# Output projection of a hybrid decoder step: residual slices in two buffers, recurrent halves of two groups first, norm sums behind the first up unit

## The chip, the cores and the metric

The kernel runs on one core of one Trainium2 chip. The metric is the device time of one launch in microseconds (us). The engines of a core work side by side and meet only at semaphores: TensorE (PE) multiplies and transposes, VectorE (DVE), ScalarE (ACT) and GpSimd (POOL) do elementwise work, and SyncE (SP) issues most of the transfers (DMA). Each engine takes its instructions in order.

## The reference

One layer of a decoder for one prompt of 1024 tokens with 16 meta tokens ahead of it, and for 8 running sequences of 4 tokens each. All is float32. Around the change it computes this:

```python
h = h + jnp.concatenate([y_a, y_b], axis=-1) @ w_out      # output projection and residual
u = jax.nn.relu(rmsnorm(h, norm_ffn) @ w_up)              # norm over 1024 features
h = h + (u * u) @ w_down
```

y_a is the result of a short gated convolution (512 channels), y_b that of a gated delta rule with a state that is carried from chunk to chunk (4 heads of 128). The model width is 1024 and the FFN is 4096 wide. New convolution and recurrent states are outputs too.

## The kernel before, in words

Tokens lie along the free dimension, features along the partitions. The 1056 columns that the output projection needs (32 of the running sequences, then 1024 of the prompt) are cut into three groups, KEPT_GROUPS, of 288, 384 and 384 columns. Each product in float32 is made of three fast matmuls: high x high, high x low and low x high parts of weights and data (lines 1342 to 1344). A group of one tile is eight k-steps, 24 matmuls. The first four k-steps read ya (ya_high, ya_low), the last four yb.

Stage 1 makes 28 tiles of 128 features of the input projection (N_IN = 28) with the convolution, the gates and the recurrence woven in. Stage 2, which the change touches, is the output projection: 8 tiles, called items f = 0 to 7 here (N_OUT = 8, weight tile N_IN + f), three groups each. Stage 3 is the FFN: 8 blocks, each with 4 up tiles; a unit is one group of one up tile. Its down part runs as sums of products of half-size blocks.

The parts of stage 2, by engine:

- SP loads the weight tile n into one of two raw buffers when the split of tile n - 2 is done (load, L591), and a residual slice f, 128 feature columns of x for all tokens, 512 KB (slice_x, L619 and L620). The first slice has a buffer of its own, xs0; all others go to xs. slice_x(1) waits for ya_low, slice_x(f) for 3f turned groups (x_slice_t), which is the last group of slice f - 1. The order on SP is written out by hand: load N_IN+3, then the recurrent state's output, slice 1, load N_IN+4, slice 2, load N_IN+5, and so on; slices 6 and 7 follow the last load. The FFN's loads (L729) come behind them.
- ACT rounds a weight tile to its high part (L983), copies a turned slice into hT (keep_slice, L1254), and makes the high part of the normed rows (hg_high, L1260). POOL makes the weights' low part (L775). In the FFN these are L1279 and L907.
- PE turns the slice of a group (turn_slice, L1748; the bank alternates between 6 and 7) and runs the group's matmuls (dense_part). turn_slice of the m-th group, m = 3f + g, waits for the slice and, from m = 2 on, for h_sq to reach m - 1, the squares of the group two before. In item 0 the order within a group is yb first, then ya, since ya comes late; group 1's yb half comes after group 0 is whole. The last recurrent tile's transposes (round_part(NT, 4), L1574) follow group 1, and group 2's yb half is put off into item 1.
- DVE adds bank and residual into hT (L2416), squares (L2420 in item 0, L2424 after), sums the squares in hsq (L2425) and makes hg_low (L2427). For item 0 it has the last recurrent tile between group 0 and group 1: yb_full (L2262) and yb_low (L2253).

At the end of stage 2 PE sums hsq over the partitions with a matrix of ones (L1801), three groups, in banks 6, 7 and 6 again. DVE turns the sums into means (L2441, rstd_mid), ACT takes the root (L1272), and DVE the reciprocal (L2444). The norm's factor is applied to the rows that come out of the up matmuls (L2452), so that these can start without it. On ACT the root stands ahead of the split of up tile 1, 2 and 3. PE's first up tile starts behind the ones-matmuls and waits once for all of hg_low.

The names that the prediction uses: x_slice_t counts turned groups, h_sq groups whose squares are summed, w_low weight tiles that are split, ya_low_s and yb_low_s tiles of ya and yb that are split.

Of the kernel before, what the change touches and what calls it, by code (L numbers as in the profile page):

```python
# [13 lines left out]
P = 128  # L14
D = 1024
KT = D // P
SEQ, META, NSEQ, LSEQ = 1024, 16, 8, 4
NH = 4
# [6 lines left out]
NT = 1 + SEQ // P  # L25
# [17 lines left out]
N_IN = len(IN_TILES)  # L43
N_OUT = D // P
# [49 lines left out]
def build(nc, x_prompt, x_sample, state_conv_a, state_conv_qkv, state_ssm, meta_tokens, norm_mix, w_in,  # L94
# [4 lines left out]
    with ctx:  # L99
# [264 lines left out]
        def up_unit(b, i, m):  # L364
            return (PER_UP + (PER_UP + PER_DOWN) * (b - 1) if b else 0) + 3 * i + m
# [29 lines left out]
        def unit_bank(u):  # L395
            return ps[UNIT_BANKS[u][0]]
# [179 lines left out]
        def _(sp):  # L576
# [33 lines left out]
            def slice_x(f):  # L610

                if f == 0:
                    sp.wait_ge(w_made, NT)
                elif f == 1:
                    sp.wait_ge(ya_low_s, NH)
                else:
                    sp.wait_ge(x_slice_t, 3 * f)
                cols, dst = slice(P * f, P * f + P), xs if f else xs0
                sp.dma_start(dst[0:NS, 0, :], xs_v[:, cols]).then_inc(x_slice[f % 2], 16)  # L619
                sp.dma_start(dst[:, 1:NT, :], xp_v[:, :, cols]).then_inc(x_slice[f % 2], 16)  # L620

# [90 lines left out]
            for n in range(N_IN + 3, N_MIX):  # L712
                if n == N_IN + 4:
                    sp.wait_ge(s_kept, NT)
                    sp.dma_start(new_ssm_prompt.rearrange("l b h d e -> d (l b h) e"), h3(S[:, :])).then_inc(s_out, 16)
                if n > N_IN + 3:
                    slice_x(n - N_IN - 3)
                load(n)
            for f in range(N_MIX - N_IN - 3, N_OUT):
                slice_x(f)  # L720

            def load_item(n, b, i, down):
# [612 lines left out]
        def _(pe):  # L1335
# [398 lines left out]
            def turn_slice(f, g):  # L1734

                m = 3 * f + g
                if m == 0:
                    pe.wait_ge(w_kept, NT)
                if m == 1:
                    pe.wait_ge(vn_kept, NT)  # L1740
                    pe.wait_ge(last_kept, N_LAST)
                pe.wait_ge(x_slice[f % 2], 32 * (f // 2 + 1))
                if m >= 2:
                    pe.wait_ge(h_sq, m - 1)
                for t in GTILES[g]:
                    o, c = kept_cols(t)
                    o -= KEPT_GROUPS[g][0]
                    ins = pe.transpose(ps[6 + m % 2][:, o:o + c],  # L1748
                                       (xs if f else xs0)[0:c, t, :], eye[0:c, 0:c])
                ins.then_inc(x_slice_t, 1)  # L1750

            def bank_free(f, g):
# [9 lines left out]
                    pe.wait_ge(acc_read_dve, dve_reads_to(N_IN + f - 2) + g + 1)  # L1762

            pe.wait_ge(w_low, N_IN + 1)
            for g in range(3):
                bank_free(0, g)
                if g < 2:
                    pe.wait_ge(yb_low_s, GTILES[g][-1] + 1)
                    dense_part(N_IN, g, mixed, range(NH, KT), first=NH, last=NH - 1)
                    if g == 0:  # L1770
                        pe.wait_ge(ya_low_s, NH)
                    dense_part(N_IN, g, mixed, range(NH), first=NH, last=NH - 1)
                else:
                    dense_part(N_IN, g, mixed, range(NH))
                turn_slice(0, g)
                if g == 1:
                    round_part(NT, 4)
            pe.wait_ge(w_low, N_IN + 2)
            bank_free(1, 0)
            dense_part(N_IN + 1, 0, mixed, range(KT - 1))  # L1780
# [11 lines left out]
                    bank_free(f, g)  # L1792
                    dense_part(N_IN + f, g, mixed, range(KT))

            pe.wait_ge(h_sq, 3 * N_OUT)
            for g, (c0, w) in enumerate(KEPT_GROUPS):
                if g == 0:
                    pe.wait_ge(x_slice_kept, 3 * N_OUT)
                if g == 2:
                    pe.wait_ge(rstd_mid, 1)  # L1800
                pe.matmul(ps[6 + g % 2][:, 0:w], one[:, 0:1].to_broadcast([P, P]), hsq[:, c0:c0 + w], start=True,  # L1801
                          stop=True).then_inc(h_sum, 1)


            def up(b, i):
                n, half = up_item(b, i), up_half(b, i) % 2
                pe.wait_ge(w_low, splits_before(n + 1))
                if b == 0 and i == 0:
                    pe.wait_ge(hg_low_s, 3 * N_OUT)
                for m, (c0, w) in enumerate(KEPT_GROUPS):  # L1810
                    u = up_unit(b, i, m)
                    bank = unit_bank(u)
                    if u in (6, 7):
                        pe.wait_ge(rstd_mid, 3)
                    else:
                        pe.wait_ge(acc_read_dve, banks_read_before(u))
                    for k in range(KT):
                        pe.matmul(bank[:, 0:w], w_h[half][:, k, :], hg_h[:, k, c0:c0 + w], start=(k == 0), stop=False)  # L1818
                        pe.matmul(bank[:, 0:w], w_h[half][:, k, :], hg_l[:, k, c0:c0 + w], start=False, stop=False)  # L1819
                        ins = pe.matmul(bank[:, 0:w], w_l[half][:, k, :], hg_h[:, k, c0:c0 + w], start=False, stop=(k == KT - 1))  # L1820
                    ins.then_inc(acc_done, 1)

            def product(b, pair, x):

# [745 lines left out]
```

## Time and profile before

| | before |
|---|---|
| median of 3 runs | 1372.61 us (1370.79 to 1376.86) |
| profiled execution | 1372.78 us |
| its span, first to last instruction | 1371.0 us |
| PE busy | 1330.6 us, 97% |
| DVE busy | 826.4 us, 60% |
| POOL busy | 537.0 us, 39% |
| ACT busy | 414.2 us, 30% |
| output projection and norm sums on PE | about 531 to 645 us |

Times in the trace count from the first instruction of the span. A view of the timeline gives start, length, engine, line, operation, tiles (out<-in), shapes and count, and in brackets how long the engine stood idle before and what released it. "Issue" as releaser means that the profile names none. A PE instruction's end is modelled; matmuls overlap, so their starts are the safer reading. L numbers are lines of the kernel.

### The profile page before, as it was taken

Reading aid. Unit: us, or ns where it says so; the run is one execution under the profiler, and the core shown is the slowest. Engines: PE = TensorE matmul, PEld = TensorE weight load, DVE = VectorE, ACT = ScalarE, POOL = GpSimd, SP = SyncE. Lnnn points to the kernel's source line nnn. Section 1 sums busy time; section 2 is a strip of 40 time slices with the busy share of each in tenths; the row PEclk is TensorE's granted clock in tenths of the full one; section 3 lists DMA queues with packets and bytes.
Section 4 is the critical chain, followed back from the end, with each engine's and each line's share of the span. In section 5 each row is a group of like instructions: output and inputs, shape, how many; then the busy total and the mean of one; then the engine's idle time right before and its main releaser. Section 6 shows DMA issues by size and latency. Waiting matters only on the chain.

```text
span 1371.0 us, 22591 instructions
## 1 busy us (share of the span) xinstructions
PE 1330.6 (97%) x9089; PEld 1298.5 (95%) x9089; DVE 826.4 (60%) x1376; ACT 414.2 (30%) x812; POOL 537.0 (39%) x550
## 2 busy tenths in 40 slices
PE   6999999899999999999999999999999999999997
PEld 4899999799999999998999999999999999999997
DVE  5466689523554536545675666756756567566855
ACT  6566552111222222323022222222322223222312
POOL 2322123211212111212247467476574565746811
PEclk9999999999999999999999999999999999999999
DMA  6123552643322222222111201212111121110213
GB/s 188 37 68 102 144 156 97 155 133 80 93 78 77 64 69 71 78 64 63 46 47 47 62 32 47 62 32 64 46 47 50 44 61 33 56 53 32 78 39 119
DMA packets 161850, 99.88 MB, mean 73 GB/s; under 512 B 19639, under 2 KB 156371, under 8 KB 161746
## 3 DMA queue, kind: packets, MB, share of 16 engines
q1 hardware_dynamic: 137216, 85.31, 21.4%
q10 hardware_dynamic: 24530, 13.13, 3.6%
q8 instruction: 72, 1.18, 0.4%
q14 instruction: 32, 0.26, 0.1%
HBM read 77.62 MB, written 20.80 MB: 72 GB/s over the span
## 4 chain that ended last, share of the span: by engine, by line
PE 85%; DVE 7%; DMA 2%; ACT 2%; issue 2%; POOL 1%; SPq 1%; DVEq 0%; ACTq 0%; POOLq 0%
PE banks L1818 9%; PE banks L1820 9%; PE banks L1819 9%; PE banks L1342 8%; PE banks L1344 8%; PE banks L1343 8%; PE banks L1835 7%; PE banks L1836 7%; PE banks L1834 7%; DVE inverse L2138 2%; DVE outer L2136 2%; PE banks L1850 1%; PE banks L1515 1%; PE banks L1851 1%; PE banks L1852 1%
## 5 line engine op out<-in xcount | busy, mean ns | idle before, releaser
L1818 PE MATMUL banks<-hg_high,w_high 128*128 128x384 f32 (+1 forms) x768 | 249.5, 325 | 0.5 <-POOL w_low L907 0.5
L1820 PE MATMUL banks<-hg_high,w_low 128*128 128x384 f32 (+1 forms) x768 | 247.6, 322 | 0.0
L1819 PE MATMUL banks<-hg_low,w_high 128*128 128x384 f32 (+1 forms) x768 | 247.3, 322 | 0.0
L2473 DVE TENSOR_TENSOR hT<-hT,banks 128x528 f32<-128x528 f32 x280 | 189.5, 702 | 84.3 <-PE banks L1836 74.6
L1342 PE MATMUL banks<-xn_high,w_high 128*128 128x384 f32 (+1 forms) x672 | 228.6, 340 | 0.1
L1344 PE MATMUL banks<-xn_high,w_low 128*128 128x384 f32 (+1 forms) x672 | 220.5, 328 | 0.0
L1343 PE MATMUL banks<-xn_low,w_high 128*128 128x384 f32 (+1 forms) x672 | 220.2, 328 | 0.0
L775 POOL TENSOR_TENSOR w_low<-w_raw,w_high 128x1024 fp32r<-128x1024 f32 x37 | 90.5, 2447 | 271.6 <-ACT w_high L983 271.6
L1818 PEld LDWEIGHTS banks<-hg_high,w_high 128*128 128x128 f32 x768 | 144.2, 188 | 2.5 <-POOL w_low L907 2.3
L1819 PEld LDWEIGHTS banks<-hg_low,w_high 128*128 128x128 f32 x768 | 144.3, 188 | 0.1
L1820 PEld LDWEIGHTS banks<-hg_high,w_low 128*128 128x128 f32 x768 | 144.2, 188 | 0.0
L1342 PEld LDWEIGHTS banks<-xn_high,w_high 128*128 128x128 f32 x672 | 128.8, 192 | 2.0 <-DVE xn_low L1914 0.6
L926 POOL TENSOR_TENSOR w_low<-w_pair,w_high 128x256 fp32r<-128x256 f32 x140 | 104.1, 761 | 67.0 <-ACT w_high L1297 67.0
L907 POOL TENSOR_TENSOR w_low<-w_raw,w_high 128x1024 fp32r<-128x1024 f32 x31 | 79.1, 2551 | 127.9 <-ACT w_high L1279 127.9
L2452 DVE TENSOR_TENSOR u_row<-banks,h_squares 128x384 f32<-128x384 f32 (+1 forms) x96 | 50.2, 523 | 131.0 <-PE banks L1820 130.8
L1343 PEld LDWEIGHTS banks<-xn_low,w_high 128*128 128x128 f32 x672 | 128.9, 192 | 0.0
L1344 PEld LDWEIGHTS banks<-xn_high,w_low 128*128 128x128 f32 x672 | 128.2, 191 | 0.0
L1836 PE MATMUL banks<-op_high_T,w_low 128*128 128x264 f32 x448 | 127.7, 285 | 0.0
L1835 PE MATMUL banks<-op_low_T,w_high 128*128 128x264 f32 x448 | 127.7, 285 | 0.0
L1834 PE MATMUL banks<-op_high_T,w_high 128*128 128x264 f32 x448 | 127.1, 284 | 0.0
L1297 ACT ACTIVATE w_high<-w_pair 128x256 fp32r<-128x256 f32 x140 | 55.5, 415 | 177.8 <-PE banks L1820 84.5
L1836 PE MATMUL banks<-op_high_B,w_low 128*128 128x264 f32 x336 | 95.8, 285 | 0.0
(316 smaller groups left out, 2804.0 us busy)
## 6 DMA issues: line engine op xcount, KB each, us to landing
w_raw<-in_w_up SPq DMA_DIRECT2D x32, 512.0 KB, 4.1
w_pair<-in_w_down SPq DMA_DIRECT2D x32, 512.0 KB, 3.4
w_raw<-in_w_in SPq DMA_DIRECT2D x28, 512.0 KB, 4.3
w_raw<-in_w_out SPq DMA_DIRECT2D x8, 512.0 KB, 4.1
x_slice<-in_x_prompt SPq DMA_DIRECT2D x8, 512.0 KB, 4.6
out<-y_tok SPq DMA_DIRECT2D x8, 512.0 KB, 2.6
x_tok<-in_x_prompt SPq DMA_DIRECT2D x2, 1536.0 KB, 14.9
v_kept_rows<-v_feat SPq DMA_DIRECT2D x4, 536.0 KB, 3.3
```

Of the source, the lines that this page charges most:

```text
L775: pool.tensor_tensor(w_l[n % 2][:, :, :], w_raw[n % 2][:, :, :], w_h[n % 2][:, :, :].bitcast(F32), ALU.subtract).then_inc(w_low, 1)
L926: pool.tensor_tensor(set_of(w_l, b, s), set_source(n, PRODUCTS[x][0]), set_of(w_h, b, s).bitcast(F32), ALU.subtract).then_inc(w_low, 1)
L1342: pe.matmul(bank[:, 0:w], w_h[n % 2][:, k, :], hi[:, c0:c0 + w], start=(k == first), stop=False)
L1343: pe.matmul(bank[:, 0:w], w_h[n % 2][:, k, :], lo[:, c0:c0 + w], start=False, stop=False)
L1344: ins = pe.matmul(bank[:, 0:w], w_l[n % 2][:, k, :], hi[:, c0:c0 + w], start=False, stop=(k == last))
L1818: pe.matmul(bank[:, 0:w], w_h[half][:, k, :], hg_h[:, k, c0:c0 + w], start=(k == 0), stop=False)
L1819: pe.matmul(bank[:, 0:w], w_h[half][:, k, :], hg_l[:, k, c0:c0 + w], start=False, stop=False)
L1820: ins = pe.matmul(bank[:, 0:w], w_l[half][:, k, :], hg_h[:, k, c0:c0 + w], start=False, stop=(k == KT - 1))
L1834: pe.matmul(bank, high[:, j, :], op_h[name][:, j, cols], start=(j == 0), stop=False)
L1835: pe.matmul(bank, high[:, j, :], op_l[name][:, j, cols], start=False, stop=False)
L1836: ins = pe.matmul(bank, low[:, j, :], op_h[name][:, j, cols], start=False, stop=(j == FB // 2 - 1))
L2473: dve.tensor_tensor(hc, hc, both, ALU.add if sign > 0 else ALU.subtract).then_inc(acc_read_dve, 1)
```

## The change

Three things are done, and nothing is computed differently.

1. Slices alternate between xs0 (even f) and xs (odd f). SP's order moves every slice from 1 on one load ahead, and slice f from 2 on waits for 3(f - 1) turned groups.
2. In item 0 PE runs the yb half of group 0 and of group 1, then waits for ya, then the ya half of group 0, its transposes, the ya half of group 1, its transposes, the last recurrent tile's transposes, and then group 2's ya half and transposes.
3. The ones-matmuls become a function that is called behind the first up unit. The single wait for all of hg_low becomes one per group in the first three units.

```diff
-                    sp.wait_ge(x_slice_t, 3 * f)
-                cols, dst = slice(P * f, P * f + P), xs if f else xs0
+                    sp.wait_ge(x_slice_t, 3 * (f - 1))
+                cols, dst = slice(P * f, P * f + P), (xs0, xs)[f % 2]
...
-                if n > N_IN + 3:
-                    slice_x(n - N_IN - 3)
+                slice_x(n - N_IN - 2)
                 load(n)
-            for f in range(N_MIX - N_IN - 3, N_OUT):
+            for f in range(N_MIX - N_IN - 2, N_OUT):
                 slice_x(f)
...
-                                       (xs if f else xs0)[0:c, t, :], eye[0:c, 0:c])
+                                       (xs0, xs)[f % 2][0:c, t, :], eye[0:c, 0:c])
...
-            for g in range(3):
+            for g in range(2):
                 bank_free(0, g)
-                if g < 2:
-                    pe.wait_ge(yb_low_s, GTILES[g][-1] + 1)
-                    dense_part(N_IN, g, mixed, range(NH, KT), first=NH, last=NH - 1)
-                    if g == 0:
-                        pe.wait_ge(ya_low_s, NH)
-                    dense_part(N_IN, g, mixed, range(NH), first=NH, last=NH - 1)
-                else:
-                    dense_part(N_IN, g, mixed, range(NH))
+                pe.wait_ge(yb_low_s, GTILES[g][-1] + 1)
+                dense_part(N_IN, g, mixed, range(NH, KT), first=NH, last=NH - 1)
+            pe.wait_ge(ya_low_s, NH)
+            for g in range(2):
+                dense_part(N_IN, g, mixed, range(NH), first=NH, last=NH - 1)
                 turn_slice(0, g)
-                if g == 1:
-                    round_part(NT, 4)
+            round_part(NT, 4)
+            bank_free(0, 2)
+            dense_part(N_IN, 2, mixed, range(NH))
+            turn_slice(0, 2)
...
-            pe.wait_ge(h_sq, 3 * N_OUT)
-            for g, (c0, w) in enumerate(KEPT_GROUPS):
...
+            def sum_h():
+
+                pe.wait_ge(h_sq, 3 * N_OUT)
+                for g, (c0, w) in enumerate(KEPT_GROUPS):
...
-                if b == 0 and i == 0:
-                    pe.wait_ge(hg_low_s, 3 * N_OUT)
                 for m, (c0, w) in enumerate(KEPT_GROUPS):
                     u = up_unit(b, i, m)
+                    if u < 3:
+                        pe.wait_ge(hg_low_s, 3 * (N_OUT - 1) + m + 1)
...
                     ins.then_inc(acc_done, 1)
+                    if u == 0:
+                        sum_h()
```

## Rows read from the trace of the kernel before

**Rows 1.** The page's chain that ended last, shares of the span by engine.
```profile
PE 85%; DVE 7%; DMA 2%; ACT 2%; issue 2%; POOL 1%; SPq 1%; DVEq 0%; ACTq 0%; POOLq 0%
```

**Rows 2.** PE's waits, whole span: line, releaser, us in total, times, longest.
```profile
PE banks L1748 <- issue: 4.2, 6, 1.0
...
PE banks L1342 <- DVE ya_low L2093: 2.6, 1, 2.6
PE banks L1801 <- DVE h_squares L2425: 1.8, 1, 1.8
```

**Rows 3.** Busy time by stretch; columns in the first line.
```profile
core 0: us, PE busy (x) PEld busy (x) DVE busy (x) ACT busy (x) POOL busy (x), PEclk, DMA share, GB/s
531.00:560.00 29.00, 26.04 (x167) 24.99 (x166) 17.73 (x28) 9.73 (x23) 5.93 (x3) 1.00 0.26 76
...
700.00:1340.00 640.00, 637.90 (x4515) 635.80 (x4514) 417.88 (x584) 172.27 (x335) 385.25 (x395) 1.00 0.16 49
```

**Rows 4.** PE's timeline at the first transposes of items 1, 2 and 6.
```profile
550.00 0.34 PE L1344 MATMUL banks<-yb_high,w_low 128*128 128x384 f32 x1
550.27 0.61 PE L1748 MATMUL banks<-c_main,x_slice 32*128 32x32 f32 x3
...
560.54 0.34 PE L1344 MATMUL banks<-yb_high,w_low 128*128 128x384 f32 x1
561.90 0.58 PE L1748 MATMUL banks<-c_main,x_slice 32*128 32x32 f32 x3 [1.03 <-issue]
...
615.32 0.59 PE L1748 MATMUL banks<-c_main,x_slice 32*128 32x32 f32 x3 [0.23 <-issue]
```

**Rows 5.** The slice loads' line (L620, 8 transfers): from issue to landing.
```profile
DMA to landing us min/median/max: 3.9/4.6/7.2
```

**Rows 6.** PE's timeline in item 0, around the wait for ya_low.
```profile
532.70 0.29 PE L1343 MATMUL banks<-yb_low,w_high 128*128 128x288 f32 x1
532.83 0.29 PE L1344 MATMUL banks<-yb_high,w_low 128*128 128x288 f32 x1
535.70 0.40 PE L1342 MATMUL banks<-ya_high,w_high 128*128 128x288 f32 x1 [2.58 <-DVE ya_low L2093]
...
537.85 0.42 PE L1342 MATMUL banks<-yb_high,w_high 128*128 128x384 f32 x1
...
540.02 0.34 PE L1342 MATMUL banks<-ya_high,w_high 128*128 128x384 f32 x1
...
542.45 0.60 PE L1574 MATMUL banks<-c_main,o_tok 128*128 128x128 f32 x4
```

**Rows 7.** DVE's timeline: the last recurrent tile.
```profile
539.23 0.69 DVE L2247 TENSOR_TENSOR o_tok<-o_tok,fo 128x512 f32<-128x512 f32 x1
...
543.09 0.75 DVE L2262 SCALAR_TENSOR_TENSOR yb_full<-banks,gdn_norm_col,gate_tile 128x512 f32<-128x512 f32 x1 [1.68 <-PE banks L1574]
544.53 0.69 DVE L2253 TENSOR_TENSOR yb_low<-yb_full,yb_high 128x512 fp32r<-128x512 f32 x1 [0.70 <-ACT yb_high L1178]
```

**Rows 8.** Timelines of PE, DVE and POOL at the projection's end.
```profile
641.39 0.34 PE L1344 MATMUL banks<-yb_high,w_low 128*128 128x384 f32 x1
...
645.32 0.59 PE L1818 MATMUL banks<-hg_high,w_high 128*128 128x288 f32 x1
...
648.79 0.34 PE L1818 MATMUL banks<-hg_high,w_high 128*128 128x384 f32 x1
...
657.15 0.29 PE L1818 MATMUL banks<-hg_high,w_high 128*128 128x288 f32 x1
...
647.53 6.75 DVE L2444 RECIPROCAL h_squares<-h_squares 128x1056 f32<-128x1056 f32 x1 [1.16 <-ACT h_squares L1272]
...
648.52 2.41 POOL L907 TENSOR_TENSOR w_low<-w_raw,w_high 128x1024 fp32r<-128x1024 f32 x1 [14.30 <-ACT w_high L1279]
```

**Rows 9.** Timelines of DVE and POOL in items 1 and 2.
```profile
553.42 1.93 DVE L2424 TENSOR_TENSOR banks<-hT 128x288 f32<-128x288 f32 x1
...
562.10 0.55 DVE L2425 TENSOR_TENSOR h_squares<-h_squares,banks 128x384 f32<-128x384 f32 x1
...
552.61 2.42 POOL L775 TENSOR_TENSOR w_low<-w_raw,w_high 128x1024 fp32r<-128x1024 f32 x1 [13.62 <-ACT w_high L983]
```

More of the change, by code:

```diff
@@ L1793, in _ @@
                     dense_part(N_IN + f, g, mixed, range(KT))
-            pe.wait_ge(h_sq, 3 * N_OUT)
-            for g, (c0, w) in enumerate(KEPT_GROUPS):
[L1797 to L1802, printed above, removed]
+            def sum_h():
+                pe.wait_ge(h_sq, 3 * N_OUT)
+                for g, (c0, w) in enumerate(KEPT_GROUPS):
+                    if g == 0:
+                        pe.wait_ge(x_slice_kept, 3 * N_OUT)
+                    if g == 2:
+                        pe.wait_ge(rstd_mid, 1)
+                    pe.matmul(ps[6 + g % 2][:, 0:w], one[:, 0:1].to_broadcast([P, P]), hsq[:, c0:c0 + w], start=True,
+                              stop=True).then_inc(h_sum, 1)
             def up(b, i):
```

## The prediction, made before the result was known

> **What bounds the kernel now.** I read the views in this order. First the chain that ended last: 85% of it is TensorE (PE), 7% VectorE (DVE), and transfers 2% [rows 1]. So a microsecond comes off only where PE is idle or does less. Then the list of what PE waited for over the whole span: three entries lie in the output projection and at its end, namely six waits of 4.2 us in total at L1748 (the transposes of the residual slice), 2.6 us at L1342 for ya_low, and 1.8 us at L1801 (the ones-matmuls) [rows 2]. Then the busy time by stretch: behind the projection, from 700 to 1340 us, PE is busy 637.9 of 640 us, so what PE gains before that is not given back there by another engine as the kernel stands; and in the stretch that holds the 2.6 us gap the granted clock is 1.00, as in the FFN [rows 3]. Closing gaps therefore earns their length and no clock. Last the timelines around the three gaps.
>
> A caution in reading them: a matmul's shown length is 0.34 us while the next one starts about 0.17 us later, so "idle before" is counted from a late, modelled end. I count from start to start.
>
> **Part 1, slices in two buffers.** "Issue" as releaser of the waits at L1748 means that no engine is named; the code leaves the slice's transfer: one buffer (xs) serves every slice but the first, SP may load slice f only when slice f-1 has been turned, and the item's last group is all that lies between. In items 2 to 7 the first transposes come late. Item 2: last matmul of item 1 at 560.54, transposes at 561.90, a gap of 1.36 us. Item 1, whose slice had long landed: 550.00 to 550.27, a gap of 0.27 us. That is what stays [rows 4]. All six together: 4.2 us idle plus 6 x 0.34 us of modelled length is 6.24 us of gaps; less 6 x 0.27 = 1.62 us, **4.6 us** is removed [rows 2, 4].
>
> What hides the transfer then: a slice leaves one whole item earlier. An item lasts (615.32 - 561.90) / 4 = 13.4 us [rows 4]; a slice lands 3.9 to 7.2 us after its issue [rows 5]. So it lies ready over 10 us ahead. If that cover were gone, the 4.6 us would be back, no more. On SP's queue nothing changes place except slice numbers: before load N_IN+3+f there is a wait for 3f turned groups in both versions, and only the next slice goes out behind it. The exceptions are at the start. Slice 1 now stands, with its wait for ya_low, ahead of load N_IN+3, which waits for a POOL split that follows ya_high in ACT's queue anyway; and load N_IN+4 now stands behind slice 2, which waits for item 0's last transposes. The weights of a load are split more than an item (13.4 us) after it goes out, so I cost these at nothing; a shift of one whole landing (7.2 us) stays hidden.
>
> What is late next: turning group 1 of an item needs the squares of the item before summed. In item 2 that sum starts at 562.10 and takes 0.55 us [rows 9]. Without the stall the transposes of group 1 would come no earlier than 560.54 + 0.27 us plus group 0's 24 matmuls (3.5 us with a restart, from 645.32 to 648.79 [rows 8]), about 564.3 us. Slack 1.6 us.
>
> A second thing is met more often: DVE's square, which reads hT twice, took 1.93 us at 553.42 while POOL's split ran from 552.61 for 2.42 us; the sum's time beside no split is 0.55 us [rows 9]. In item 1, which had no stall, square and split met; in a later item without its stall group 0 ends up to 1.1 us nearer to the split, so they may meet in six more. The price of a meeting is some 1.4 us on DVE. It is hidden: who waits is group 2's transposes, behind group 1's 24 wide matmuls, 2 x (540.02 - 537.85) = 4.3 us [rows 6], against 0.55 + 1.93 + 0.55 = 3.0 us of DVE with the delay. I take nothing for it (rival D is what it costs if it falls elsewhere). The Trainium skill (SBUF — State Buffer, "Who interferes with whom") says that a DVE instruction with two SBUF inputs and a GpSimd instruction that reads SBUF exclude one another for a whole instruction. By that rule, the 1.93 us agree, and each of the six meetings holds the square to the split's end.
>
> **Part 2, both recurrent halves first.** PE's first half group ends its issue at 532.83 and the next matmul, which needs ya_low, starts at 535.70; a step here is 0.13 us (532.70 to 532.83), so 2.7 us are lost [rows 6]. ya_low is made by DVE behind ACT from the last input tile; nothing there waits for this group, so 535.70 stays. Into the gap goes group 1's recurrent half, 12 matmuls from 537.85 to 540.02, **2.2 us** [rows 6]. About 0.6 us remains. Its inputs (tile 5 of yb, bank 1) are long ready: the same instruction waits at 537.85 for nothing, and what it needs hangs on input tiles long done.
>
> Behind it PE runs 2.2 us ahead of DVE's chain. First meeting: the last tile's transposes, at 542.45 before and near 540.3 now, need o_tok, made at 539.23 + 0.69 = 539.92 [rows 6, 7]: 0.4 us spare. Second: yb_low, whose chain starts with yb_full at 543.09 after those transposes [rows 7]. DVE stood idle 1.68 us before that, so it can start 1.7 us earlier and no more, 0.5 us less than PE. But PE needs yb_low only before group 2's recurrent half, whose last matmul is at 550.00 [rows 4] and whose first is 11 steps of 0.17 before, at 548.1; yb_low was ready at 544.53 + 0.69 = 545.22 [rows 7], 2.9 us earlier. The short wait of item 1's second group for squares hangs on group 2's end and moves with it. Bounds: 1.7 (should PE be held to DVE's advance) to 2.2 us. I take 2.2, since the spare times cover the difference.
>
> **Part 3, ones-matmuls behind the first up unit.** The projection's last matmul issues at 641.39 [rows 8], the ones-matmuls wait for the last squares: 0.34 us of modelled length plus 1.8 us idle [rows 2], less a step of 0.17, is **2.0 us**. The first up unit now fills it: its bank is read, its weights were split an item earlier, and its new wait asks only for group 0 of the last hg_low. At its end the squares are there, so the ones-matmuls cost what they cost before, with their own short wait for the first mean. The trace shows no ones-matmul straight behind a dense group; by the restart of 0.3 us in the first up unit (3.5 us against 24 steps of 0.13 = 3.2) [rows 6, 8] it costs 0 to 0.5 us more. I take 0, since that restart is paid once either way. Part 3: 1.5 to 2.0 us.
>
> Queued behind the moved step: DVE's mean, ACT's square root, DVE's reciprocal (6.75 us) and, on ACT, the split of up tile 1, then POOL's. All begin 3.2 - 2.0 = 1.2 us later than before. POOL's split of tile 1 ended at 648.52 + 2.41 = 650.93 and would end at 652.1; PE wants it at 657.15 - 2.0 = 655.1 [rows 8]: 3.0 us spare. DVE's first up rows wait for the reciprocal, which would end near 655.5, with three of eight banks full.
>
> **Sum.** 4.6 + 2.2 + 2.0 = 8.8 us; I take 8.6, the last digits of start times being what they are. The profiled execution took 1372.78 us (span 1371.0 and 1.8 around it), 0.2 us above the median of 1372.61. So 1364.2 for an execution like it, and 1364.0 us for the median.
>
> **Rivals.**
> A. The slices' stalls are smaller in most executions than in the profiled one, since they hang on a transfer's landing, 3.9 to 7.2 us. If all six were as the shortest, 0.23 us at 615.32 [rows 4], a gap of 0.57 - 0.27 = 0.3 us each, part 1 is worth 1.8 us; with 2.2 and 1.5 that is 5.5 us: 1367.1. For it: the stalls run from 0.23 to 1.03 us. Against: the profiled time is the median's.
> B. The change doesn't do what it says for the slices: slice f still leaves late, held on SP by a load or a wait ahead of it. Part 1 is nil, 4.2 us remain: 1368.4. For it: SP waits in order. Against: the wait order is the old one, and over 10 us would have to be lost.
> C. Slower. The moved ones-matmuls hold ACT at the square root; the split of up tile 1 stands behind it, POOL's behind that, and PE stops at its second up tile. The price is one for one beyond the 3.0 us spare, and the kernel is slower than before once tile 1 is 3.0 + 8.6 = 11.6 us late; 18.5 us late makes 1379.5. For it: that queue is strict. Against: its longest instruction is 2.41 us, and POOL's split ran inside the reciprocal (648.52 within 647.53 + 6.75) without being stretched [rows 8].
> D. POOL's split holds DVE's square on the path. If it meets not group 0's square but the one that group 1's transposes wait for, a whole split of 2.42 us less the 1.6 us of slack is 0.8 us an item, 5 us in six: 1369.0. For it: the 1.93 us at 553.42. Against: in item 2 the square and sum before 562.10 ran unstretched [rows 9], and where they stand to the split is not changed. The rule behind this case is that of the Trainium skill (SBUF — State Buffer, "Who interferes with whom").
>
> **How the numbers follow.** Forecast 0.70, A 0.18, B 0.05, C 0.03, D 0.04. About 0.5% (6.9 us, so 1365.7 us) is what a measurement of this kernel can tell from no change. The forecast is faster by more (0.70), A, B and D lie within it (0.27), C beyond (0.03). The range goes from the fastest run less the full sum, 1370.8 - 8.8 = 1362, with 0.5 us for the rounding of the starts 1361.5, to 1368, which takes in A.
>
> **What would show it.** Right: no wait at L1748 of items 2 to 7, each gap 0.27 us; ya_low's wait at 0.4 to 0.6 us; the first up unit directly behind the last matmul, the ones-matmuls 3.2 us later; PE at its second up tile without a wait. Wrong: a wait of the transposes for h_squares, of the transposes of o_tok for DVE, of L1818 for w_low, or the gain of these gaps found again as idle PE beyond 660 us.

## The result, and the profile after

| | before | after |
|---|---|---|
| median, first comparison (6 runs each) | 1371.61 us (1370.24 to 1376.86) | 1362.18 us (1361.99 to 1363.06) |
| ratio, first comparison | | 0.9922, 95% interval 0.9910 to 0.9935 |
| ratio, second and third comparison | | 0.9936 (0.9924 to 0.9948), 0.9931 (0.9919 to 0.9942) |
| profiled execution, its span | 1372.78, 1371.0 us | 1363.06, 1361.2 us |

By these ratios the change makes the kernel faster by 0.64 to 0.78%, which is 8.8 to 10.7 us; the two medians of the first comparison alone differ by 9.4 us. The prediction said 1364.0 us, a gain of 8.6, with a range of 1361.5 to 1368. All three comparisons give more than 8.6. The direction and the removal of the three gaps hold. Two of the prediction's steps do not: the size of part 1, and the sentence that closing gaps earns no clock. Their errors have opposite signs.

PE's waits after, from 525 to 660 us (columns as in [rows 2]):

```profile
PE banks L1341 <- DVE ya_low L2094: 0.5, 1, 0.5
PE banks L1747 <- DVE h_squares L2421: 0.4, 1, 0.4
```

Against [rows 2]: the six waits for slices are gone, the 2.6 us for ya_low have become 0.5, and no wait is left at the ones-matmuls. The 0.4 us for h_squares (item 1, group 1) was there before too:

```profile
PE banks L1748 <- DVE h_squares L2420: 0.4, 1, 0.4
```

PE's timeline after, at the four places that the prediction worked on:

```profile
533.73 0.34 PE L1343 MATMUL banks<-yb_high,w_low 128*128 128x384 f32 x1
534.55 0.40 PE L1341 MATMUL banks<-ya_high,w_high 128*128 128x288 f32 x1 [0.48 <-DVE ya_low L2094]
...
548.42 0.52 PE L1747 MATMUL banks<-c_main,x_slice 128*128 128x128 f32 x3 [0.39 <-DVE h_squares L2421]
...
582.77 0.34 PE L1343 MATMUL banks<-yb_high,w_low 128*128 128x384 f32 x1
583.04 0.61 PE L1747 MATMUL banks<-c_main,x_slice 32*128 32x32 f32 x3
...
633.71 0.34 PE L1343 MATMUL banks<-yb_high,w_low 128*128 128x384 f32 x1
633.88 0.29 PE L1817 MATMUL banks<-hg_high,w_high 128*128 128x288 f32 x1
...
637.07 2.11 PE L1801 MATMUL banks<-h_squares,one 128*128 128x288 f32 x6
638.73 0.63 PE L1817 MATMUL banks<-hg_high,w_high 128*128 128x384 f32 x1
...
647.39 0.29 PE L1817 MATMUL banks<-hg_high,w_high 128*128 128x288 f32 x1
```

The last yb matmul of group 1 now stands 0.8 us ahead of the first ya one, where [rows 6] has 2.87. Item 4's first transposes follow after 0.27 us, as item 1's always did [rows 4]. The first up unit follows the projection's last matmul at a plain step of 0.17 us, and the ones-matmuls come behind it.

Where the time came from is best read by cutting the stretch at three events that every version has. A runs from DVE's start on ya_low (533.24 after) to the transposes of group 1 of item 1 (548.42). B runs on to the projection's last matmul (633.71), and C to the second up tile's first matmul (647.39).

| us | A | B | C | sum |
|---|---|---|---|---|
| before, first profile | 17.29 | 89.72 | 15.76 | 122.77 |
| after | 15.18 | 85.29 | 13.68 | 114.15 |
| gain | 2.11 | 4.43 | 2.08 | 8.62 |
| forecast | 2.2 | 4.6 | 2.0 | 8.8, taken as 8.6 |

Behind C nothing is given back. Busy time after, columns as in [rows 3], the second line 640 us of FFN from the same place as there:

```profile
531.00:560.00 29.00, 28.13 (x180) 26.72 (x179) 19.27 (x32) 11.47 (x26) 6.01 (x4) 1.00 0.36 102
690.20:1330.20 640.00, 637.90 (x4515) 635.79 (x4515) 417.73 (x584) 172.23 (x335) 385.21 (x395) 1.00 0.16 49
```

PE is busy 637.90 us of these 640, to the hundredth what it was. Counted to the end of the span, what follows C takes 713.81 us after and 713.85 before. So in this pair of profiles the 8.6 is met to 0.02 us. The spans differ by 9.8 us, though. The other 1.14 us lie ahead of the change, where DVE starts on ya_low at 534.38 before and at 533.24 after. Over all profiles taken of all versions this start varies from 530.2 to 535.6 us. It goes with the clock between 60 and 70 us: in the six profiles where that is granted at 0.83, the one of before among them, ya_low starts at 534.2 us in the mean, and in the twelve with 1.00 at 532.2. Both values occur in either kernel, so nothing says that the change makes it.

### The profile page after: what moved, and what is told of

The parts are those of the page before. It is cut to its first block, busy times and chain, and to the rows that moved or that the text cites. A ratio compares the mean times of both kernels' runs of the same rounds, so it can differ in the third digit from the quotient of the medians.

```text
span 1361.2 us, 22593 instructions
## 1 busy us (share of the span) xinstructions
PE 1329.1 (98%) x9089; PEld 1297.2 (95%) x9089; DVE 826.5 (61%) x1376; ACT 413.6 (30%) x812; POOL 536.5 (39%) x550
## 3 DMA queue, kind: packets, MB, share of 16 engines
q1 hardware_dynamic: 137216, 85.31, 21.6%
## 4 chain that ended last, share of the span: by engine, by line
PE 85%; DVE 7%; DMA 3%; ACT 2%; issue 1%; POOL 1%; SPq 1%; DVEq 0%; ACTq 0%; POOLq 0%
PE banks L1817 9%; PE banks L1819 9%; PE banks L1818 9%; PE banks L1341 8%; PE banks L1343 8%; PE banks L1342 8%; PE banks L1836 7%; PE banks L1837 7%; PE banks L1835 7%; DVE inverse L2139 2%; DVE outer L2137 2%; PE banks L1851 1%; PE banks L1514 1%; PE banks L1852 1%; PE banks L1853 1%
## 6 DMA issues: line engine op xcount, KB each, us to landing
x_tok<-in_x_prompt SPq DMA_DIRECT2D x2, 1536.0 KB, 15.8
```

## Experiments

**Each part alone, and the change again.** Theory: the three parts remove separate gaps and add up, each gap for its length. Rival: one part carries the gain.

The kernel before with two buffers for the slices:

```diff
-                    sp.wait_ge(x_slice_t, 3 * f)
-                cols, dst = slice(P * f, P * f + P), xs if f else xs0
+                    sp.wait_ge(x_slice_t, 3 * (f - 1))
+                cols, dst = slice(P * f, P * f + P), (xs0, xs)[f % 2]
...
+                slice_x(n - N_IN - 2)
```

> Part 1 alone, on the kernel before: slices in two buffers, SP's order one load earlier. Theory (the forecast's sum): the waits of L1748 in items 2 to 7 are gone, each gap from the last matmul to the transposes is 0.27 us, the time falls by 4.6 us (ratio 0.9966). Rival A (the profiled stalls were larger than those of most executions): 1.8 us (0.9987). Rival B (slice still late): waits stay, 0.

The kernel before with both recurrent halves first (the change's second part and nothing else):

```diff
-            for g in range(3):
+            for g in range(2):
                 bank_free(0, g)
...
+            pe.wait_ge(ya_low_s, NH)
+            for g in range(2):
+                dense_part(N_IN, g, mixed, range(NH), first=NH, last=NH - 1)
```

> Part 2 alone, on the kernel before: both recurrent halves ahead of the wait for ya. Theory: PE's wait at the first ya matmul falls from 2.6 to about 0.4 us and nothing behind it stops PE: 2.2 us less (ratio 0.9984). Rival (PE is held to DVE's advance at the last recurrent tile): 1.7 us and a wait of about 0.5 us at L1573 or in item 1.

The kernel before with the ones-matmuls moved:

```diff
+                    if u < 3:
+                        pe.wait_ge(hg_low_s, 3 * (N_OUT - 1) + m + 1)
...
+                    if u == 0:
+                        sum_h()
```

> Part 3 alone, on the kernel before: ones-matmuls behind the first up unit. Theory: no wait for h_squares at the ones-matmuls, 2.0 us less (ratio 0.9985), PE reaches the second up tile without a wait. Rival C: a wait of the second up tile for POOL's split appears and takes the gain back.

And the kernel after once more, beside them:

> The changed kernel once more, for a narrower interval and a second profile. Theory 1: the change is worth 8.6 us where it was made (ratio 0.9937); what the first comparison showed beyond that lies ahead of the output projection, in a stretch of lower granted clock that some executions have and others not, so a second profile shows the same 8.6 us between the making of ya_low and the second up tile, and a different start. Theory 2: the change itself brings more than 8.6 us (ratio 0.992): then the extra is found again ahead of the projection or behind the second up tile, in this profile too.

| | ratio to before | gain, us | A | B | C |
|---|---|---|---|---|---|
| p1_slices | 0.9972 (0.9963 to 0.9982) | 3.8 | 18.54 | 85.30 | 17.29 |
| p2_halves | 0.9980 (0.9971 to 0.9989) | 2.7 | 15.18 | 88.41 | 15.76 |
| p3_sums | 0.9982 (0.9971 to 0.9993) | 2.5 | 17.28 | 89.69 | 13.68 |
| after_again | 0.9936 (0.9924 to 0.9948) | 8.8 | 15.18 | 85.30 | 13.69 |

The three gains add up to 9.0 us where all three together give 8.8; each of the four is known to within 1.2 to 1.7 us. No part carries the rest, and each part shortens its own stretch to the value of after: p1 B, p2 A, p3 C. The second profile of after has the stretch of the first to 0.02 us (114.17) and another start (534.19), as the first theory about it said.

One thing fits neither theory. In p1_slices, A and C are longer than in the kernel before, though nothing in them was touched. Its windows of 2 us (columns as in [rows 3]), the first four from the wait for ya_low on, the rest around that of the ones-matmuls:

```profile
532.00:534.00 2.00, 0.40 (x1) 0.40 (x2) 1.71 (x2) 1.20 (x2) 0.72 (x1) 0.76 0.00 0
534.00:536.00 2.00, 2.00 (x10) 2.00 (x10) 1.80 (x1) 0.00 (x0) 1.89 (x2) 0.50 0.38 103
536.00:538.00 2.00, 2.00 (x13) 1.81 (x13) 1.03 (x3) 0.41 (x1) 0.89 (x1) 0.89 0.69 200
538.00:540.00 2.00, 2.00 (x13) 2.00 (x12) 1.25 (x3) 0.54 (x1) 0.00 (x0) 1.00 0.96 283
...
638.00:640.00 2.00, 1.69 (x4) 1.11 (x5) 1.24 (x3) 1.01 (x1) 0.00 (x0) 0.71 0.00 0
640.00:642.00 2.00, 2.00 (x6) 1.19 (x5) 0.83 (x2) 0.00 (x0) 0.00 (x0) 0.50 0.00 0
642.00:644.00 2.00, 2.00 (x16) 2.00 (x16) 0.85 (x2) 1.68 (x2) 0.00 (x0) 0.93 0.00 0
```

After each of the two idle stretches the granted clock is at 0.50, the lower of its two levels (1.2 instead of 2.4 GHz), and comes back some 3 us later. So the prediction's "no clock" was open again, and the rest of the study is about it.

**The slices loaded twice.** The prompt's part of each slice from f = 2 on is loaded a second time, into a spare tile, and PE waits for both. This lengthens the transfer that the two buffers are to hide.

```diff
+                if f >= 2:
+                    sp.dma_start(x_spare[f % 2][:, 1:NT, :], xp_v[:, :, cols]).then_inc(x_slice[f % 2], 16)
...
-                pe.wait_ge(x_slice[f % 2], 32 * (f // 2 + 1))
+                pe.wait_ge(x_slice[f % 2], 32 + 48 * (f // 2))
```

Put into the kernel before and into the kernel after:

> The kernel before with the prompt part of each slice from item 2 on loaded twice, the second time into unused space, and PE waiting for both. It measures the cover of the transfer. Theory: with one buffer the transfer is on the path, so each added microsecond of landing is added to the six waits at L1748: 2 to 4.6 us an item, 12 to 28 us slower. Rival (the waits had another cause than the transfer): no change.

> The changed kernel with the same doubled transfer. Theory: a slice has over 10 us to spare, so the time is that of the changed kernel within 0.3% and no wait at L1747 appears. Rival (the cover is thin): waits at L1747 as in the kernel before, some us an item.

Measured: the kernel before with it takes 1390.62 us, ratio 1.0129 (1.0114 to 1.0145). The kernel after with it takes 1364.49 us, ratio 0.9939 (0.9922 to 0.9956), as without it. Two buffers hide even twice the load: no wait at the transposes for a slice, and B is 85.31. In the kernel before, where the waits grow with the load, PE's waits show the price; first they, then busy time by stretch:

```profile
PE banks L1751 <- issue: 14.0, 6, 3.0
PE banks L1345 <- DVE ya_low L2096: 2.6, 1, 2.6
PE banks L1804 <- DVE h_squares L2428: 1.8, 1, 1.8
```
```profile
530.00:560.00 30.00, 26.77 (x159) 25.27 (x157) 17.02 (x27) 9.46 (x23) 5.91 (x3) 0.94 0.28 83
560.00:600.00 40.00, 32.17 (x189) 31.39 (x190) 14.40 (x28) 9.74 (x17) 7.12 (x3) 0.91 0.36 105
600.00:640.00 40.00, 36.19 (x218) 35.22 (x216) 16.42 (x32) 9.68 (x18) 4.78 (x2) 0.96 0.26 73
640.00:680.00 40.00, 36.04 (x203) 34.33 (x203) 24.11 (x30) 8.87 (x12) 7.60 (x3) 0.91 0.25 66
```

The waits for slices grew from 4.2 to 14.0 us, by 9.8. The time grew by 17.7 us (1.29% of 1371.88), and the stretch from ya_low to the split of the fourth up tile by 19.0 (154.75 against 135.74). Some 9 us are not idle time. By the granted clock they are matmuls at the lower level: 0.91 over 40 us is 7.2 us at half rate and so up to 3.6 us lost, 0.94 over 30 is 1.8 and 0.96 over 40 is 1.6; the four lines add up to at most 10.6.

**The ones-matmuls one and two units later still.** This tests rival C, whose point was that the split of up tile 1 has about 3.0 us to spare.

```diff
-                    if u == 0:
+                    if u == 1:
```

> The changed kernel with the ones-matmuls behind the second up unit instead of the first, 4.2 us later. It measures the spare time of the queue root, split on ACT, split on POOL. Theory: spare is 3.0 us, so PE waits about 1.1 us at the second up tile (L1817 for w_low) and the time is 1.1 us above the changed kernel's. Rival (the queue has more room, or the price isn't one for one): no wait.

The same with `u == 2`:

> The changed kernel with the ones-matmuls behind the third up unit, 8.4 us later. Theory: 8.4 less 3.0 is a wait of about 5.3 us at the second up tile, and the time is 5.3 us above the changed kernel's. Rival: as for the second unit, no wait; or a larger one, if the reciprocal and the rows behind it stop PE as well.

Measured: ratios 0.9941 (0.9920 to 0.9962) and 0.9982 (0.9972 to 0.9993). PE's wait for the split, first kernel and second:

```profile
PE banks L1817 <- POOL w_low L906: 1.0, 1, 1.0
```
```profile
PE banks L1817 <- POOL w_low L906: 5.1, 1, 5.1
```

A unit of 24 matmuls of 384 columns takes 4.2 us, so with 3.07 us to spare (below) waits of 1.1 and 5.3 had to come. C grew by 1.16 and by 5.31 us. So rival C's queue and its point are real, and within C its price is one for one; the change stays inside it. But the second kernel lost more than its wait, which its expectation of 5.3 us above the kernel after did not allow for. From the second up tile's first matmul to the split of the fourth tile it takes 15.30 us where after takes 12.97, another 2.33. Its windows:

```profile
645.00:650.00 5.00, 0.26 (x1) 0.26 (x2) 3.85 (x2) 2.98 (x3) 2.66 (x2) 0.80 0.00 0
650.00:655.00 5.00, 5.00 (x22) 5.00 (x23) 4.90 (x5) 0.00 (x0) 2.01 (x1) 0.52 0.68 187
655.00:660.00 5.00, 5.00 (x32) 5.00 (x31) 3.75 (x8) 0.00 (x0) 0.00 (x0) 1.00 0.08 22
```

Nearly 5 us at half rate after the wait, which is the 2.3. So the price is one for one only while the clock holds.

**The kernel before, four more profiles, and p1_slices once more.** No edit. If a fall comes in some executions only, the kernel before must show it too.

> The kernel before, unchanged, profiled once more. First profile: granted clock 1.00 over 530 to 560 and over 640 to 680 us, although PE had just idled 2.58 us (for ya_low) and 1.83 us (for the ones-matmuls) there. Theory (the clock falls after these gaps in some executions, not in all): among the profiles of this kernel at least one shows under 0.98 in one of the two stretches, and that execution's time from the multiplication that writes ya_low (DVE) to the second up tile's first matmul is above the first profile's 122.77 us by what the half rate costs (a stretch of 30 us at 0.94 is 3.6 us at half rate, some 1.8 us lost). Rival (in this kernel a gap costs its length and nothing else): 1.00 in both stretches again and 122.8 us, within 0.2.

> The kernel before, a third profile of it; two so far show the clock at 1.00 over 530 to 680 us. Theory (the clock falls after the gaps for ya_low and for the ones-matmuls in some executions): under 0.98 in 530 to 560 or in 640 to 680 us in at least one of the three further profiles. Rival (the falls belong to the kernels in which they were seen, not to the kernel before): 1.00 in both stretches in all of them.

> The kernel before, a fourth profile. Theory and rival as for the third: under 0.98 in 530 to 560 or 640 to 680 us in at least one of the three, or 1.00 in all. Beside it, both: PE's waits for the slices add up to between 3.0 and 4.2 us here as in the first two.

> The kernel before, a fifth profile. Theory and rival as for the third and the fourth. If one of the three falls, the stretch from the multiplication that writes ya_low to the third up tile's split on POOL is 1 to 2 us longer in it than in the others, less what its waits for the slices differ.

> The kernel before with the slices in two buffers, profiled a second time; its first profile had the clock at 0.94 over 530 to 560 and at 0.97 over 640 to 680 us. Theory (a fall comes in some executions, whatever the kernel, where the two gaps stand): either value, 0.94 or 1.00, each with its own length of the stretch: some 2.5 us shorter than in the first profile where it is 1.00 in both. Rival (the clock follows from the order of the work, the same in each execution): 0.94 and 0.97 again.

| us | waits for slices | A | B | C | clock 530:560 | clock 640:680 |
|---|---|---|---|---|---|---|
| before, first | 4.2 | 17.29 | 89.72 | 15.76 | 1.00 | 1.00 |
| before_b | 3.1 | 17.27 | 88.67 | 15.77 | 1.00 | 1.00 |
| before_d | 3.7 | 17.28 | 89.21 | 17.25 | 1.00 | 0.96 |
| before_e | 2.7 | 17.28 | 88.38 | 17.37 | 1.00 | 0.96 |
| before_f | 2.1 | 17.29 | 87.93 | 15.79 | 1.00 | 1.00 |
| p1_slices | 0 | 18.54 | 85.30 | 17.29 | 0.94 | 0.97 |
| p1_look | 0 | 17.29 | 85.30 | 17.24 | 1.00 | 0.98 |

(p1_look also has 0.98 over 600 to 640 us, as its ones-matmuls begin at 637.28.) The kernel before falls as well, in two of five executions, and p1_slices in its second profile at one of the two places. So one and the same kernel falls in some executions and not in others. The other kernels that keep one of the two waits say the same: p2_halves keeps the 1.83 us and p3_sums the 2.58 us, both at 1.00, and double_before fell behind both (A 18.71, C 17.36). That is five falls in nine profiles behind the 1.83 us, and two in nine behind the 2.58 us. The waits for slices were expected between 3.0 and 4.2 us; the last two profiles of the kernel before have 2.7 and 2.1. Over the seven profiles of the table it came four times in C at 1.5 us and once in A at 1.26 us, a mean of some 1.0 us; in the five of the kernel before alone it is 0.6. C has two values and nothing between them, 15.8 and 17.3. What 1.5 us of it looks like, in PE's timeline, first the ones-matmuls of the first profile of before, then before_d; [rows 8] has the same up unit at the full clock:

```profile
643.56 2.21 PE L1801 MATMUL banks<-h_squares,one 128*128 128x288 f32 x6 [1.83 <-DVE h_squares L2425]
```
```profile
639.59 2.95 PE L1801 MATMUL banks<-h_squares,one 128*128 128x288 f32 x6 [1.83 <-DVE h_squares L2425]
641.76 1.01 PE L1818 MATMUL banks<-hg_high,w_high 128*128 128x288 f32 x1
...
643.06 0.44 PE L1818 MATMUL banks<-hg_high,w_high 128*128 128x288 f32 x1
643.30 0.44 PE L1819 MATMUL banks<-hg_low,w_high 128*128 128x288 f32 x1
643.54 0.44 PE L1820 MATMUL banks<-hg_high,w_low 128*128 128x288 f32 x1
...
644.95 0.30 PE L1820 MATMUL banks<-hg_high,w_low 128*128 128x288 f32 x1
645.09 0.30 PE L1818 MATMUL banks<-hg_high,w_high 128*128 128x288 f32 x1
...
646.29 0.34 PE L1818 MATMUL banks<-hg_high,w_high 128*128 128x384 f32 x1
```

The wait ahead is the same 1.83 us to the hundredth. Then the ones-matmuls take 2.17 us to the next start (639.59 to 641.76) instead of 1.76 (643.56 to 645.32), and the unit 4.53 (641.76 to 646.29) instead of 3.47, with steps of 0.24 us that become 0.13. Together 1.47 us. The Trainium skill (TensorE: Matmul & The Clock Gate, Part 1: The HAM clock gate) says that one kernel shows a different number of slow matmuls at its start from run to run; these profiles agree, and show it behind a wait in the middle of the kernel, with none in some executions.

**The idle stretches filled with idle work.** The kernel before, with matmuls of no use in the two gaps: 12 ahead of group 0's recurrent half, 9 ahead of the ones-matmuls. No useful instruction can start earlier by it, so only the clock can gain.

```diff
+                    if g == 0:
+                        for k in range(12):
+                            pe.matmul(out_bank(N_IN, g)[:, 0:288], yb_h[:, 0, 0:128], yb_h[:, 0, 0:288], start=(k == 0), stop=(k == 11))
                     dense_part(N_IN, g, mixed, range(NH, KT), first=NH, last=NH - 1)
...
+            pe.wait_ge(x_slice_kept, 3 * N_OUT)
+            pe.wait_ge(h_sq, 3 * N_OUT - 1)
+            for k in range(9):
+                pe.matmul(ps[6][:, 0:384], yb_h[:, 0, 0:128], yb_h[:, 0, 0:384], start=(k == 0), stop=(k == 8))
             pe.wait_ge(h_sq, 3 * N_OUT)
```

> The kernel before, with matmuls that compute nothing of use put where PE idles: 12 of 288 columns (1.6 us) ahead of the recurrent half of group 0, into the bank that this group opens afresh right after, and 9 of 384 columns (1.55 us) ahead of the ones-matmuls. No step of the work can start earlier by it: the gap for ya_low shrinks from 2.6 to some 1.0 us and that ahead of the ones-matmuls from 1.8 to some 0.3, the ya_low and the squares come when they came. Theory (idling PE costs clock in some executions): the median falls below that of the kernel before, by 0.5 to 2 us (ratio 0.9985 to 0.9996), its slowest executions most of all, and the fastest stays where it was. Rival (a gap is worth its length and nothing else): same time, ratio 1.000 within 0.0005, same spread (1369.7 to 1376.9).

Measured: 1370.88 us, ratio 0.9986 (0.9978 to 0.9995), 1.9 us faster (0.7 to 3.0). The slowest of its 11 executions took 1371.08 us, where 17 of the kernel before beside it reach 1374.09. The waits fell to 1.0 and 0.3 us as meant:

```profile
PE banks L1342 <- DVE ya_low L2098: 1.0, 1, 1.0
PE banks L1806 <- DVE h_squares L2430: 0.3, 1, 0.3
```

A and C of its profile are 17.28 and 15.77, the values of before without a fall: no step moved. The rival, a gap worth its length and nothing else, allowed for a ratio of 0.9995 and more, and the interval ends there. So the times speak against it, if narrowly: work that does nothing made the kernel faster. What excludes it is the half rate in the profiles of before_d and before_e. The kernel is also faster at its fastest (1368.68 against 1370.2 us), which the theory did not expect, and 1.9 us is more than the 0.6 to 1.0 that the profiles above give for the falls; the interval reaches down to that. With one profile, that the falls are gone is not shown.

**The waits that are left.** The kernel after, with its three remaining waits covered: slice 0's transposes go ahead of the wait for ya_low, item 1's first group keeps three k-steps behind its transposes instead of one, and group 2's ones-matmul gets a bank of its own.

```diff
+            for g in range(2):
+                turn_slice(0, g)
             pe.wait_ge(ya_low_s, NH)
             for g in range(2):
                 dense_part(N_IN, g, mixed, range(NH), first=NH, last=NH - 1)
-                turn_slice(0, g)
...
-            dense_part(N_IN + 1, 0, mixed, range(KT - 1))
+            dense_part(N_IN + 1, 0, mixed, range(KT - 3))
...
-                    if g == 2:
-                        pe.wait_ge(rstd_mid, 1)
-                    pe.matmul(ps[6 + g % 2][:, 0:w], one[:, 0:1].to_broadcast([P, P]), hsq[:, c0:c0 + w], start=True,
+                    pe.matmul(ps[(6, 7, 5)[g]][:, 0:w], one[:, 0:1].to_broadcast([P, P]), hsq[:, c0:c0 + w], start=True,
```

> The kernel after, with its three remaining waits of PE covered: slice 0's transposes of groups 0 and 1 go ahead of the wait for ya_low (0.5 us there), the second output tile's first group keeps three k-steps behind its transposes instead of one (0.39 us of wait for the squares), and group 2's ones-matmul writes to a bank of its own, so that it doesn't wait for the first root (0.4 us). If each gap goes by its length, 1.3 us below the kernel after, ratio to the kernel before 0.992 to 0.9935 where the kernel after has 0.9925 to 0.994. If the new order only moves the waits (the transposes then wait for slice 0, or for the rows that are kept of the last chunk), the same time as after.

What group 2's ones-matmul waits for, in the code, is the first mean (rstd_mid), not the root. Beside this kernel, the kernel after unchanged:

> The kernel after, unchanged, beside the three others on one chip. Both theories: 1362 to 1364 us, ratio 0.992 to 0.994, all executions within 3 us, and clock 1.00 over 530 to 680 us, as no gap over 0.6 us is left in that stretch.

Measured: 1360.85 us, ratio 0.9921 (0.9909 to 0.9933), against 1363.42 us and 0.9931 for after. In the profiles the stretch is 113.10 us against 114.15. Of the 1.3 us expected, 1.05 came: A is 0.84 shorter; C gave 0.17 instead of 0.4; and a wait for o_tok is new, since PE has caught up with DVE there:

```profile
PE banks L1573 <- DVE o_tok L2247: 0.2, 1, 0.2
```

The intervals of the two ratios overlap, so it is the profile that says this kernel is ahead of the kernel after, not the times.

## Why the prediction was right or wrong

**Part 2**: right. 2.11 us against 2.2, 0.48 us of wait left against 0.4 to 0.6. o_tok's spare time was given as 0.4 us. It is now ready at 538.09 + 0.69 = 538.78, and its transposes start at 539.20 without a wait.

**Part 3**: right, 2.08 against 2.0. The restart that might have cost up to 0.5 us more was not paid at the ones-matmuls (1.66 us, 1.76 before). It moved behind them: the first up unit takes 3.19 us where it took 3.47, and the next two together 8.66 (638.73 to 647.39) where they took 8.36. The chain behind them, DVE's and POOL's timelines:

```profile
640.93 6.75 DVE L2445 RECIPROCAL h_squares<-h_squares 128x1056 f32<-128x1056 f32 x1 [1.16 <-ACT h_squares L1271]
```
```profile
641.93 2.39 POOL L906 TENSOR_TENSOR w_low<-w_raw,w_high 128x1024 fp32r<-128x1024 f32 x1 [15.96 <-ACT w_high L1278]
```

The split ends at 644.32, and PE wants it at 647.39: 3.07 us to spare, 3.0 said. Counting what stands behind a moved step on each queue gave rival C's point to 0.1 us, and the two later positions confirmed it in C.

**Part 1**: the mechanism is right, the term of 4.6 us was too large: its size was that of one execution. Every gap became 0.27 us, and B is the same 85.3 us in every profile of a kernel with two buffers. But before, the stalls hang on when a transfer lands, as double_before shows, and vary from execution to execution. Over the five profiles of the kernel before B is 88.78 us in the mean (88.82 with p2_halves, p3_sums and warm_before, whose slices have one buffer too), so part 1 is worth 3.5 us by the profiles and not the 4.6 taken; the profile that the prediction used has the largest B of the five. The timed 3.8 us of p1_slices (2.5 to 5.1) cannot tell the two apart. This is the direction of rival A, whose 1.8 us was too far. What the text set against rival A, that the profiled time is the median's, was no argument: an execution with smaller stalls can be as long for another reason. before_e shows it, with 2.7 us of stalls, a slow C and a stretch of 123.03 us against the first profile's 122.77.

**"Closing gaps therefore earns their length and no clock"**: this step failed. It put the clock at nothing in the sum, and rested on the 1.00 of one profile [rows 3]. The 1.00 was true there, but in two of five executions the clock is at half rate after the 1.83 us ahead of the ones-matmuls, and each time that costs 1.5 us, 0.6 us in the mean of the five. After the 2.58 us for ya_low it fell in none of the five, and once in the two of p1_slices (1.26 us). All three profiles of the kernel after stay at 1.00 from 530 to 680 us.

Over the five profiles of the kernel before, A + B + C is 122.45 us in the mean; 122.45 - 114.15 = 8.3. That is 2.1 + 3.5 + 2.1 by length and 0.6 by clock. That the forecast's 8.6 came near it is in part luck: a term that was 1.1 too large stood beside one that was missing. What the timed comparisons give beyond 8.3 (0.5 to 2.4 us) is not pinned to a place, and its cause stays open; 8.3 lies within the intervals of the second and third comparison, and 0.6 us short of the first's: the falls may be commoner in the timed executions than in the five profiled ones, and the start of ya_low varies by itself. Speaking for the falls, the mean granted clock of the timed executions is 0.9917 (26 of before) against 0.9924 (5 of after_again), and 0.9918 (17) against 0.9928 (5 of after_c). Multiplied by the span that is some 1.0 and 1.4 us, as an estimate that takes PE to be busy all the while. With five executions of after each time it is a hint and no more, and it does not say where in the kernel the clock was lower.

**Rivals B and D**: out. No slice is late after, and no transposes wait for a square beyond item 1's old 0.4 us. The square does meet POOL's split in the items 2 to 7, as the text expected, but only at the split's end: it takes 0.74 to 0.75 us in all six, where it took 0.47 in five of them before, and nobody waits. One of the five:

```profile
566.19 0.47 DVE L2424 TENSOR_TENSOR banks<-hT 128x288 f32<-128x288 f32 x1
```

For these six the 1.4 us a meeting was five times too large; it is the price in item 1, where the square begins early in the split.

## What to carry to other kernels

Here a wait of PE of 1.8 us cost 3.3 in some executions: look at the granted clock behind it, and in several executions, since one profile at 1.00 only says that the clock did not fall that time. A stall that hangs on a transfer's landing has a spread, so size it from several profiles or give its bounds, and do not take a profiled time at the median as proof that each term in it is typical. When a step moves back, follow every queue behind it to the first engine that waits: its spare time could be read here to a tenth of a microsecond.

## What the runs showed of the hardware

The clock after an idle stretch: after the same 1.83 us PE went on at the full rate in some executions and at half rate in others (C of 15.8 or 17.3 us); after 5.1 us it ran at half rate for nearly 5 us in the one profile; and with six waits of up to 3.0 us in a row (double_before) the time at half rate cost some 9 us, nearly as much as the waits had grown (9.8).

DVE's square, which reads hT twice, beside POOL's split, after, items 1 and 2, DVE first:

```profile
550.17 1.93 DVE L2425 TENSOR_TENSOR banks<-hT 128x288 f32<-128x288 f32 x1
561.89 0.75 DVE L2425 TENSOR_TENSOR banks<-hT 128x288 f32<-128x288 f32 x1
```
```profile
549.36 2.42 POOL L774 TENSOR_TENSOR w_low<-w_raw,w_high 128x1024 fp32r<-128x1024 f32 x1 [11.50 <-ACT w_high L982]
559.92 2.40 POOL L774 TENSOR_TENSOR w_low<-w_raw,w_high 128x1024 fp32r<-128x1024 f32 x1 [8.14 <-ACT w_high L982]
```

The splits end at 551.78 and 562.32, the squares at 552.10 and 562.64: both 0.32 us later, however early they began. In [rows 9] it is 555.35 against 555.03, again 0.32. Alone the square takes 0.47. So the price of a meeting is what is left of the split when the square begins, less some 0.15 us. The Trainium skill (SBUF — State Buffer, "Who interferes with whom") says that a DVE instruction with two SBUF inputs contends with a GpSimd instruction that reads SBUF, that the shared port pair is an exclusive lock, and that issue order decides who blocks. These three agree: the square is held by the earlier split to that split's end.
